# Expert weights in pairs of units: 4 MB transfers with rows of 32 KB into four double slots

**Profiler page.** The page is one execution under the profiler, slowest core; times in us unless marked ns, Lnnn a source line. Parts: engine busy times, 40 slices in busy tenths (PEclk is TensorE's granted clock), DMA queues, the critical chain, the costliest instruction groups (busy, mean ns, idle before and its releaser), DMA issues.

```text
span 2472.3 us, 34934 instructions
## 1 busy us (share of the span) xinstructions
PE 2434.7 (98%) x13871; PEld 1716.8 (69%) x13871; DVE 915.0 (37%) x1744; ACT 887.6 (36%) x1454; POOL 1009.1 (41%) x428
## 2 busy tenths in 40 slices
PE   8999999999999999999999999999999999999999
PEld 6744444444444434468889899888888898998887
DVE  5622222222222222253238764332432387653322
ACT  6411110111010111144457634544444477425443
POOL 0000000000000000038878445788788784546886
PEclk9999999999999999999999999999999999999999
DMA  7799999999999999936555333465555553324554
GB/s 284 283 374 429 430 429 430 430 429 430 430 429 430 429 430 429 384 122 203 190 168 177 108 103 128 156 207 188 176 189 194 167 177 118 120 94 154 198 186 145
DMA packets 96415, 653.66 MB, mean 264 GB/s; under 512 B 10720, under 2 KB 13072, under 8 KB 69552
## 3 DMA queue, kind: packets, MB, share of 16 engines
q1 hardware_dynamic: 96304, 652.11, 68.3%
HBM read 651.01 MB, written 1.06 MB: 264 GB/s over the span
## 4 chain that ended last, share of the span: by engine, by line
PE 86%; DMA 11%; DVE 1%; ACT 1%; POOL 0%; issue 0%; SPq 0%; DVEq 0%; ACTq 0%
PE bank L2185 19%; PE bank L818 13%; PE bank L618 10%; PE bank L619 10%; PE bank L620 10%; DMA ring<-in_expert_units 9%; PE bank L819 7%; PE bank L2172 4%; PE bank L1213 3%; PE bank L2193 2%; DMA scratch<-in_expert_units 1%; PE bank L2511 1%; PE bank L2201 1%; PE bank L1091 1%; PE bank L1062 1%; PE bank L1169 0%
## 5 line engine op out<-in xcount | busy, mean ns | idle before, releaser
L605 POOL TENSOR_TENSOR w_lo<-raw,w_hi 128x1024 fp32r<-128x1024 f32 (+2 forms) x424 | 1008.9, 2408 | 1451.0 <-ACT w_hi L599 1451.0
L2185 PE MATMUL bank<-ring,scratch 128*64 128x512 f32 x2304 | 514.1, 596 | 12.3 <-DMA ring<-in_expert_units 11.2
L818 PE MATMUL bank<-hT_both,w_hi 128*128 128x512 f32 x1408 | 496.8, 398 | 1.7 <-DVE hT_both L709 1.7
L599 ACT CAST w_hi<-raw 128x1024 fp32r<-128x1024 f32 (+2 forms) x424 | 422.5, 1042 | 170.1 <-PE bank L620 155.3
L819 PE MATMUL bank<-hT_both,w_lo 128*128 128x256 f32 x1408 | 395.3, 281 | 0.0
L2185 PEld LDWEIGHTS bank<-ring,scratch 128*64 128x64 f32 x2304 | 158.2, 137 | 329.9 <-issue 301.7
L818 PEld LDWEIGHTS bank<-hT_both,w_hi 128*128 128x128 f32 x1408 | 264.4, 188 | 67.2 <-issue 3.4
L819 PEld LDWEIGHTS bank<-hT_both,w_lo 128*128 128x128 f32 x1408 | 266.1, 189 | 0.6
L2421 DVE TENSOR_TENSOR scratch<-bank,scratch 128x512 f32<-128x512 f32 x64 | 44.3, 691 | 595.7 <-PE bank L2201 591.6
L896 DVE TENSOR_REDUCE scratch<-bank 128x256 f32<-128x512 f32 x88 | 60.8, 691 | 356.7 <-PE bank L819 356.7
L2185 PE MATMUL bank<-scratch 128*64 128x512 f32 x768 | 172.1, 596 | 2.8 <-DMA scratch<-in_expert_units 2.8
(11 more groups left out here) (374 smaller groups left out, 3372.9 us busy)
## 6 DMA issues: line engine op xcount, KB each, us to landing
ring<-in_expert_units SPq DMA_DIRECT2D x144, 2048.0 KB, 29.9
raw<-in_layer_halves SPq DMA_DIRECT2D x408, 512.0 KB, 4.3
scratch<-in_expert_units SPq DMA_DIRECT2D x48, 2048.0 KB, 30.8
ring<-in_first_units SPq DMA_DIRECT2D x12, 1024.0 KB, 10.7
scratch<-in_ple_units SPq DMA_DIRECT2D x2, 2048.0 KB, 9.9
raw<-in_layer_halves SPq DMA_DIRECT2D x8, 424.0 KB, 3.3
scratch<-in_norm_gains SPq DMA_DIRECT2D x6, 512.0 KB, 6.1
raw<-in_layer_halves SPq DMA_DIRECT2D x4, 384.0 KB, 3.7
```

Of the source, the lines that this page charges most:

```text
L599: k.nc.scalar.copy(k.w[0][i % SPLIT_SLOTS][:, at], k.raw[n % RAW_SLOTS][:, 0:at.stop - at.start]).then_inc(k.shared("weights_hi"), 1)
L605: k.nc.gpsimd.tensor_tensor(k.w[1][i % SPLIT_SLOTS][:, at], k.raw[n % RAW_SLOTS][:, 0:at.stop - at.start], k.w[0][i % SPLIT_SLOTS][:, at], ...
L818: nc.tensor.matmul(bank[:, :], w[0], both, start=start, stop=False)
L2185: last = nc.tensor.matmul(b[g * SL:(g + 1) * SL, :], lhsT[:, c, :], w[:, c, g, :], start=start and c == 0, stop=stop and c == 3)
```

**Old kernel.**

- time, median of 3 runs: 2476.53 us (2473.13 to 2477.83)
- the profiled execution: 2474.18 us, span 2472.3 us, granted TensorE clock 0.996
- PE busy: 2434.7 us, 98% of the span
- matmuls of the units (L2185): 3072, 596 ns each
- loads of units: 192 of 2048 KB, median 29.9 us (ring) and 30.8 us (scratch) from issue to landing
- first matmuls of a unit: at 125.00 us
- two turns early in the stage: the same 13.88 us piece of the chain begins at 537.90 and 565.88 us: 27.98 us a turn
- the last unit's matmuls end: at 1038.98 us

**Task.**

```python
D_MODEL = 1024; SEQ = 256; N_EXPERTS = 32; TOP_K = 4; D_EXPERT = D_MODEL

def moe(h, w_router, b_router, w_gate_up, b_gate_up, w_down, b_down):
    logits = (hf @ w_router + b_router).astype(jnp.float32)
    topv, topi = lax.top_k(logits, TOP_K)
    gates = jax.nn.softmax(topv, axis=-1)
    ...
    def expert_block(args):
        xb, e = args
        gu = xb @ w_gate_up[e] + b_gate_up[e]          # w_gate_up (32, 1024, 2048)
        g, u = gu[:, :D_EXPERT], gu[:, D_EXPERT:]
        g = jnp.minimum(g, SWIGLU_LIMIT)
        u = jnp.clip(u, -SWIGLU_LIMIT, SWIGLU_LIMIT)
        glu = g * jax.nn.sigmoid(SWIGLU_ALPHA * g)
        return ((u + 1.0) * glu) @ w_down[e] + b_down[e]   # w_down (32, 1024, 1024)

def reference(...):
    x = first_block(...)       # attention and pooling, moe, a gated projection
    return second_block(x, ...)
```

**Change tried.** Two units that follow each other become one block in device memory, with their rows side by side (32 KB a partition), and are loaded by one transfer of 4 MB into one of four double slots. The host lays the weights out so before the launch. The first two units alone are still loaded by two transfers, into the halves of the first double slot. TensorE waits for a pair before its first unit; SyncE waits for the second unit's matmuls of a pair and then loads the next pair into its place, four pairs ahead. The count of first units read falls away. The amount of memory for the ring is the same.

```diff
--- before.py
+++ after.py
@@ -21,7 +21,7 @@
 DFF = 2816
 FC = DFF // P
 UNIT = 4096
-SLOTS, EXTRA_SLOTS = 6, 2
+SLOTS, EXTRA_SLOTS, PAIRS = 6, 2, 4
 FIRST_UNITS, PLE_UNITS, EXPERT_UNITS = 6, 3, 6
 FFN_IN_UNITS, FFN_OUT_UNITS = FC // 2, 6
 PLE_WORDS = [UNIT, UNIT, UNIT // 2]
@@ -124,7 +124,7 @@
         self.bank = [ctx.enter_context(nc.psum_tensor(f"bank{b}", [P, 512], F32)) for b in range(8)]
         sem = lambda name: ctx.enter_context(nc.semaphore(name))
 
-        self.arrived = [sem(f"weights_arrived{i}") for i in range(SLOTS + EXTRA_SLOTS)]
+        self.arrived = [sem(f"pair_arrived{i}") for i in range(PAIRS)]
         self.stored = sem("output_stored")
 
         self.later_arrived = [sem(f"later_weights_arrived{i}") for i in range(RAW_SLOTS)]
@@ -141,7 +141,8 @@
             half = lambda part, i: first.enter_context(self.nc.sbuf_tensor(f"first_{part}{i}", [P, 4, 512], F32R))
             self.first_w = [[half(part, i) for part in ("hi", "lo")] for i in range(4)]
         sb = lambda name, shape, dt=F32: ctx.enter_context(self.nc.sbuf_tensor(name, shape, dt))
-        self.ring = [sb(f"ring{i}", [P, UNIT]) for i in range(SLOTS)] + [self.s(at, UNIT) for at in PLE_W]
+        self.pair = [sb(f"ring{i}", [P, 2 * UNIT])[:, :] for i in range(PAIRS - 1)] + [self.s(PLE_W[0], 2 * UNIT)]
+        self.ring = [pair[:, i * UNIT:(i + 1) * UNIT] for pair in self.pair for i in range(2)]
         self.hT = sb("hT", [P, KC, S])
 
     def layer_memory(self, ctx):
@@ -1796,22 +1797,25 @@
 
         def expert(slot):
 
-            sp.dma_start(k.ring[slot] if slot >= SLOTS else k.ring[slot][:, :], dram["expert_units"][slot]).then_inc(k.arrived[slot], 16)
+            at = slot % 2 * UNIT
+            sp.dma_start(k.ring[slot], dram["expert_units"][slot // 2, :, at:at + UNIT]).then_inc(k.arrived[slot // 2], 16)
+
+        def expert_pair(pair):
+
+            sp.dma_start(k.pair[pair], dram["expert_units"][pair]).then_inc(k.arrived[pair], 16)
 
         sp.wait_ge(*k.at("first_split", 5 * KC))
         expert(0)
         k.filled(sp, ("oT", 0, 1))
         with k.inside("moe"):
             moe_biases_sync(k, sp, dram)
-        for slot in range(SLOTS, SLOTS + EXTRA_SLOTS):
-            expert(slot)
+        expert_pair(PAIRS - 1)
         sp.wait_ge(*k.at("first_split", 6 * KC))
         expert(1)
         for v in range(2):
             b, n = uses.at["wout", 1, v]
             sp.wait_ge(k.bank_full[b], n + 1)
-            expert(2 + 2 * v)
-            expert(3 + 2 * v)
+            expert_pair(1 + v)
 
     @block.tensor
     def _(pe):
@@ -1985,7 +1989,8 @@
 M_BGU, M_BDOWN, M_ROUTE = 5508, 7556, 8580
 LIMIT, ALPHA = 7.0, 1.702
 TURNS = ROUNDS * E + 1
-GROUP, GROUP_UNITS = 4, 24
+TURN_PAIRS = EXPERT_UNITS // 2
+GROUP, GROUP_PAIRS = 4, 4 * TURN_PAIRS
 BIG = 1e30
 
 
@@ -2088,22 +2093,18 @@
 
         def load(group, m):
 
-            ahead = SLOTS + EXTRA_SLOTS + m
-            it, u = group * GROUP + m // EXPERT_UNITS, m % EXPERT_UNITS
-            if u % 2 == 0:
-                sp.wait_ge(k.sem("first_unit_read"), it * (EXPERT_UNITS // 2) + u // 2 + 1)
-            else:
-                turn_filled(sp, (("rows", 0), ("rows", 1), ("y",))[u // 2], it)
-            sp.sem_inc(k.sem("unit_released"), 1)
-            nxt = ((group * GROUP + ahead // EXPERT_UNITS) & (E - 1)) * EXPERT_UNITS + ahead % EXPERT_UNITS
-            slot = ahead % (SLOTS + EXTRA_SLOTS)
-            to = k.ring[slot] if slot >= SLOTS else k.ring[slot][:, :]
-            sp.dma_start(to, dram["expert_units"][bass.ds(nxt, 1)].rearrange("o p n -> (o p) n")).then_inc(k.arrived[slot], 16)
+            ahead = PAIRS + m
+            it = group * GROUP + m // TURN_PAIRS
+            turn_filled(sp, (("rows", 0), ("rows", 1), ("y",))[m % TURN_PAIRS], it)
+            sp.sem_inc(k.sem("pair_released"), 1)
+            nxt = ((group * GROUP + ahead // TURN_PAIRS) & (E - 1)) * TURN_PAIRS + ahead % TURN_PAIRS
+            to = ahead % PAIRS
+            sp.dma_start(k.pair[to], dram["expert_units"][bass.ds(nxt, 1)].rearrange("o p n -> (o p) n")).then_inc(k.arrived[to], 16)
 
         with sp.Fori(0, last) as group:
-            for m in range(GROUP_UNITS):
+            for m in range(GROUP_PAIRS):
                 load(group, m)
-        for m in range(GROUP_UNITS - SLOTS - EXTRA_SLOTS):
+        for m in range(GROUP_PAIRS - PAIRS):
             load(last, m)
         sp.wait_ge(full_of["y",], last * GROUP + (GROUP - 1))
         with k.inside("ple"):
@@ -2177,9 +2178,10 @@
 
             at = turn * EXPERT_UNITS + u
             slot, before = at % (SLOTS + EXTRA_SLOTS), at // (SLOTS + EXTRA_SLOTS)
-            pe.wait_ge(k.arrived[slot], group * (16 * GROUP_UNITS // (SLOTS + EXTRA_SLOTS)) + 16 * (before + 1))
-            unit = k.ring[slot] if slot >= SLOTS else k.ring[slot][:, :]
-            w = unit.rearrange("p (c g n) -> p c g n", c=4, g=2)
+            if u % 2 == 0:
+                first = 2 if slot == 0 else 1
+                pe.wait_ge(k.arrived[slot // 2], group * (16 * GROUP_PAIRS // PAIRS) + 16 * (before + first))
+            w = k.ring[slot].rearrange("p (c g n) -> p c g n", c=4, g=2)
             for c in range(4):
                 for g in range(2):
                     last = nc.tensor.matmul(b[g * SL:(g + 1) * SL, :], lhsT[:, c, :], w[:, c, g, :],
@@ -2208,14 +2210,14 @@
                 for half in range(2):
                     turn_evacuated(pe, ("gather", half), it)
                 b, full = turn_claim(pe, ("rows", 0), it)
-                product(0, group, turn, b, xsel[:, 0:4, :], True, False).then_inc(k.sem("first_unit_read"), 1)
+                product(0, group, turn, b, xsel[:, 0:4, :], True, False)
                 product(1, group, turn, b, xsel[:, 4:8, :], False, True).then_inc(full, 1)
 
                 turn_evacuated(pe, ("selT",), it)
                 turn_evacuated(pe, ("y",), it)
                 scatter()
                 b, full = turn_claim(pe, ("rows", 1), it)
-                product(2, group, turn, b, xsel[:, 0:4, :], True, False).then_inc(k.sem("first_unit_read"), 1)
+                product(2, group, turn, b, xsel[:, 0:4, :], True, False)
                 transposed(0, it)
                 product(3, group, turn, b, xsel[:, 4:8, :], False, True).then_inc(full, 1)
 
@@ -2232,7 +2234,7 @@
                 last.then_inc(full, 1)
                 b, full = turn_claim(pe, ("y",), it)
                 pe.wait_ge(*k.at("act_ready", it * 2 + 1))
-                product(4, group, turn, b, acts[:, 0:4, :], True, False).then_inc(k.sem("first_unit_read"), 1)
+                product(4, group, turn, b, acts[:, 0:4, :], True, False)
                 pe.wait_ge(*k.at("act_ready", it * 2 + 2))
                 product(5, group, turn, b, acts[:, 4:8, :], False, True).then_inc(full, 1)
         for half in range(2):
@@ -3313,7 +3315,8 @@
     return {
         "x": i["x"], "const": const, "fvec": fvec, "lvec": lvec, "onehot": onehot, "lnc": lnc, "poolmat": poolmat,
         "rel_bias": i["rel_bias"], "w_pool": i["w_pool"], "first_units": stack_units(first),
-        "expert_units": np.concatenate([gate_up, down], axis=1).reshape(E * EXPERT_UNITS, P, UNIT),
+        "expert_units": np.ascontiguousarray(np.concatenate([gate_up, down], axis=1).reshape(E, EXPERT_UNITS // 2, 2, P, UNIT)
+                                               .transpose(0, 1, 3, 2, 4)).reshape(E * EXPERT_UNITS // 2, P, 2 * UNIT),
         "b_gu": np.ascontiguousarray(i["b_gate_up"][0].reshape(E, 2, 2, 4, P).transpose(4, 0, 2, 3, 1)).reshape(P, E, 16), "b_down": i["b_down"],
         "ple_units": stack_units(ple), "pT": np.ascontiguousarray(i["p"][0, 0].T), "g_final": np.ascontiguousarray(rows_of(i["g_final"])),
         "layer_halves": stack_halves([a for l in range(LAYERS) for a in layer_parts(i, l)]),
```

**Predicted.** From about 600 us the expert stage was taken as bound by weight transfers, so delays at its start and end show in full. +3.5, +4.1 and -3 us net +4.6: 2481 us, range 2474 to 2487.

**Outcome.** New time over old: 1.0013, so close to no change.

| | before | after |
|---|---|---|
| median, 20 runs each | 2476.1 us | 2479.1 us |
| ratio, with its 95% interval | | 1.0013 (1.0007 to 1.0019) |
| the profiled execution, its span | 2474.18, 2472.3 us | 2475.93, 2474.1 us |
| PE busy | 98% | 98% |

The change costs 3.0 us, with 1.7 to 4.7 us as the interval: it is slower, but by less than 0.2%. One of the 20 runs after took 3048.75 us at a granted clock of 0.751, a slow state that the ratio leaves out; the other 19 have a median of 2478.95 us.

A forecast was written before the change was run, and what follows sets the result against it.

The forecast's parts named there:

- the three mechanisms: Expert stage: later restart of the loads (+3.5 us), later last use (+4.1 us), fewer rows and transfers (-3 us).
- The first refill: Start of the expert stage: first slots released after both units' products, 7.04 us instead of about 3.5; +3.5 us.
- The last turn: End of the expert stage: from landing to TensorE's end 29.0 us with pairs, 24.9 now; +4.1 us.
- The faster stream: Weight transfers over 184 units, 898 us: half the rows and transfers save 0.35%, -3 us, an estimate.
- No starved engine in the bound part: Expert stage: two or three pairs stay queued, 20 to 29 us of transfers, so no DMA engine starves.
- The other side: Weight stream: longer rows stream 1.4% faster, at 436 GB/s, saving 12.6 us, to 2471.5 us; faster given 0.10.
- the first term: Start of the expert stage: DMA engines idle until both units of a pair are used; +3.5 us.

**Why the prediction was right, and which term was mis-sized.**

The forecast was +4.6 us, in a range of -2.5 to +10.5 around the time before; measured are +3.0 us (ratio 1.0013, interval 1.0007 to 1.0019). It left the chances even between a change within 0.2% and one that is slower by more; the 0.13% measured lie within. The direction held, and each of the three mechanisms; the first acts in more than one place. The main cause of the slower time is that the pair, not the unit, became the grain at both ends of a stream that sets the pace: it restarts one unit's products later and its last bytes are used later. With the kernel before changed in only this (release by pairs, then also wait by pairs, 2 MB transfers as before) the time rose by 3.7 and by 6.7 us. Longer rows gave back most of it.

**The first refill, forecast at +3.5 us: 3.4 measured.** The step was that between the load of the first slots and the first release the DMA engines stand idle, and that the pair makes this idle time one unit's products longer. From the first product to the first load into a freed place were 4.10 us before (125.00 to 129.10) and 7.47 us after (125.55 to 133.02). With the release by pairs alone, on 2 MB transfers, the kernel took +3.7 us (ratio 1.0018, 1.0007 to 1.0029). The size is right, the place is too narrow. The engines run short a second time between 150 and 155 us (share 0.80 before, 0.83 after), and there too the load that ends it waits for a pair: it goes out 25.60 us after the first product before (fifth unit, at 150.60) and 28.59 us after (third pair, at 154.14), 3.0 us later. So the term belongs to the releases of the whole restart, and not to the first load alone.

A run of the kernel after with only its first refill loaded unit by unit bears on this in two ways. Its time was 2474.59 us beside 2475.35 for the kernel before (ratio 0.9994, 0.9985 to 1.0004): no cost is left. Its trace has the first load 2.1 us earlier, but the engines then run dry until the second pair (share 0.41 from 140 to 145 us), and the last turn's second pair lands at 1022.62 us where it landed at 1022.32. So that the one moved transfer removes the whole cost is not shown.

**The last turn, forecast at +4.1 us: 4.1 measured in the traces.** From TensorE's start on the last turn's first two units, as they land, to the end of its last unit are 24.9 us before (1014.11 to 1038.98) and 29.0 after (1012.74 to 1041.74). Before, the second unit was the one awaited; the first had already been used. Now both start at its landing, and a second wait comes up, 0.70 us for the next pair. It costs only once: inside the stream TensorE has slack, since it needs 27.98 us of a 29.1 us turn. With release and wait by pairs on 2 MB transfers the kernel took +6.7 us (ratio 1.0028, 1.0017 to 1.0039) and showed the same 29.0 us.

**The faster stream, forecast at -3 us by a guess: -5.5 us.** This is the term that was mis-sized. The step was to take half of the gap between a mean of 430 GB/s and one 5 us stretch of 433: a short stretch prices nothing, as the kernel before itself has full 5 us stretches of 403 GB/s (90 to 95 us) and of 436 (145 to 150). The turn went from 29.28 us to 29.10 us (12.58 MB at 429.8 and 432.4 GB/s), 0.18 us in each of 30.7 turns that are loaded in the stage. With 4 MB transfers of 16 KB rows the turn stayed at 29.28 us, so it is the length of the rows and not the number of transfers. That the forecast total still came within 1.6 us of the measured one is no merit of this term, which was a guess.

The Trainium skill, "DMA: Bandwidth & Descriptors", Specifications, gives the ceiling of the fabric as 435 GB/s; the prediction noted that if the whole distance to it were overhead of rows or transfers, about 5 us would be saved. The traces agree with that size: 5.5 us were saved, and 429.8 became 432.4 GB/s, half of the distance to 435.

**No starved engine in the bound part, as forecast.** The mean of the stretch from 600 to 900 us rose from 430 to 432 GB/s with four double places in the ring instead of eight single ones. With the release by pairs on 2 MB transfers it was 430 as well. Only the restart runs short, as said above.

**The other side, a stream 1.4% faster at 436 GB/s and a time of 2471.5 us:** it did not come; the stream became 0.6% faster.

**The sum.** +3.4, +4.1 and -5.5 make +2.0 us, forecast +4.6, measured +3.0 (1.7 to 4.7). In the two profiled executions the stage ends 2.76 us later (1041.74 against 1038.98), of which 0.55 us is the first product starting later at 125.55, which the change does not explain: TensorE's granted clock was 0.66 in the 5 us ahead of it. So from the first product to the end of the last unit the change costs 2.2 us. The same distance, again against the kernel before, grew by 4.6 us with the release by pairs alone, by 8.3 with release and wait by pairs, by 7.9 with 4 MB transfers of 16 KB rows, and by 2.6 with the first refill by units, 1.8 of which is a low clock in the first products. The terms of each, added up, come within 1.2 us of these distances, but for the last: without the first term it would be -1.4 us (+4.1 and -5.5), and it is +0.8 with the low clock taken off.

What stays open: the cost of the last turn was not taken away by itself in the kernel after (that would have needed its last loads by units); it is shown by traces and by a run that adds it, whose interval overlaps that of the run without it. And why the run with the first refill by units has a median 3.8 us nearer to the kernel before than the kernel after has, where its one trace gives at most 1.4 us, is not explained. The two medians come from different series, and one trace is a weak witness: the part of the program behind the stage, which no edit touches, takes 1430.0 to 1433.3 us in the six traces.

**What to carry to other kernels.**

Where a stream of loads sets the pace, coarser transfers cost at its two ends and not in its middle: the refills of the restart come one grain later and the last grain is used later. Both are read off rows: the first product to the loads behind it, and the last landing to the last use. A larger row may pay for it in the middle; price that by bytes over the turn time of many turns. Before splitting only the first refill, look for the next stretch in which the DMA engines run short: an earlier first load gains only what the following releases let through. And take a distance between two events of one trace before a cost is called removed, and not the median alone.

**What the runs showed of the hardware.**

A row of 32 KB moves slightly faster here than two of 16 KB (29.10 and 29.28 us for a turn of 12.58 MB), and whether rows of 16 KB come in transfers of 2 or of 4 MB does not matter (29.28 us both). A turn has 768 rows of 16 KB or 384 of 32 KB, shared by 16 engines, so an engine has 29.28 x 16 / 768 = 610.0 ns for a row of 16 KB and 29.10 x 16 / 384 = 1212.5 ns for one of 32 KB; the difference to two short ones, 7.5 ns, would be a fixed cost of a row, an estimate from these two lengths alone. Without it 16 KB would take 602.5 ns, which is 435 GB/s on 16 engines.

TensorE's clock is a source of the scatter at this place. In four of the six profiled executions the granted clock was 0.53 to 0.66 in the 5 us from 120 to 125, which is the lower of its two levels, 1.2 GHz, for most of the stretch, and 1.00 in the kernel before; in the sixth, with the first refill by units, it was 0.73 there and 0.59 in the next 5 us. Ahead of it lies the routing, where TensorE has short waits for VectorE. They do not tell the executions apart (busy 4.69 and 4.35 of 5 us from 110 to 120 before, 4.69 and 4.34 after), so why the clock fell in five and not in one is open. In the run with release by pairs alone the first product began 3.2 us later than before for this reason, as much as the effect under study. So the sizes above are taken between two events of one trace, and not from the position of one event in two traces:

```profile
120.00:125.00 5.00, 5.00 (x10) 2.16 (x9) 1.11 (x12) 1.28 (x1) 0.00 (x0) 0.53 0.92 393
```

This is the window ahead of the first products in the run with release by pairs alone; the last three columns are the granted clock, the DMA share and GB/s.
